# A hybrid-attention trunk layer on eight cores: attention, y stage and loads rewritten, the gates in one piece ahead of attention

## The chip, the cores and the metric

One Trainium2 chip, all eight NeuronCores, one launch. Each core handles a quarter of one of the two sequences (2048 tokens of 8192) with 256 tokens of halo on either side; the cores do not talk to each other. Inside a core five engines run their own instruction streams: TensorE (PE) multiplies, VectorE (DVE) and ScalarE (ACT) do elementwise work, GpSimd (POOL) does small scalar work and issues the loads that turn f32 into bf16, and SyncE (SP) issues the other loads and stores. Each engine takes its instructions strictly in program order and waits on semaphores. The metric is device time in microseconds of the slowest core, the median of several runs.

## What is computed

One residual layer. Shapes: tokens 2 x 8192, width 1024, 8 heads of 64 in each attention, hidden width 2816.

```
h = rms_norm(x, g1);  P = h @ w_in          # q_A k_A v_A q_B k_B v_B gate_A gate_B
A = neighbourhood_attention(norm(q_A), norm(k_A), v_A)   # 8 x 16 window on a 128 x 64 grid, bias
B = sliding_window_attention(norm(q_B), norm(k_B), v_B)  # +-128 tokens, 2 kv heads, sink, bias
y = sigmoid(gate_A) * (A @ w_branch_a) + sigmoid(gate_B) * (B @ w_branch_b)
x = x + y @ w_out
x = x + (silu(h2 @ w_gate) * (h2 @ w_up)) @ w_down       # h2 = rms_norm(x, g2)
```

## The kernel before

The program is written out by hand: what Python emits in order is what every engine runs in order, and each wait is placed explicitly (`W(engine, token)`). There is no scheduler. A core has 20 tiles of 128 tokens, 16 of its own and 4 of halo. It runs four stages.

**Projections.** For each tile `A_load` fetches x, `A_stat` squares it on ACT and takes the power -1/2 on POOL (L385), `A_scale` scales it on DVE (L394), `A_tx` transposes it on PE (L405), and ACT copies it to `hT`. `A_groups` then multiplies it with all columns of `w_in`: nine groups of eight matmuls (L438) for an own tile, four of them the gates g0 to g3, which ACT passes through a sigmoid (L476) and SP stores to `gts` in HBM. Of each q or k group ACT keeps a raw copy (L450) and a square (L456), DVE sums the square by head (L459); once a tile POOL takes one power of 26 columns (L488). One tile later `A_normalize` multiplies (L510) and `A_ttr` transposes (L529). `mid_hook` puts the normalisation of the tile before and the scaling of the tile after next into the middle of a tile's groups. The weights stay in SBUF as one block `Win`.

**Attention.** 128 slots, five for A and three for B a tile of queries. A slot is eight score matmuls of 128 keys by 128 queries (L669), one exponential of 1024 columns (L674), one product with a table of exponentiated biases (L684) and eight output matmuls of 65 columns (L702). Tables are loaded after the projections.

**The y stage.** A tile at a time: transpose the attention output (L815), multiply with the branch weights (L836, L839), combine with the gates loaded back from HBM (L847 to L852), transpose, multiply with `w_out` (L876), add x, store, normalise (L892 to L902), transpose. POOL issues the weights of the next stage here (L749, L752).

**Feed-forward.** Four quarters of 512 tokens: 22 pairs of gate and up groups (L989, L994), SiLU on ACT (L999), product on DVE (L1003), then 176 down matmuls (L1016).

Of the kernel before, what the change touches and what calls it, by code (L numbers as in the profile page):

```python
# [38 lines left out]
_HPERM_A = [0, 2, 4, 6, 1, 3, 5, 7]  # L39


def _cbA(h):
    return (h % 2) * 4 + h // 2


def tabA_index(t, j):
# [8 lines left out]
    return j


def tabB_index(t, j):
# [4 lines left out]
    return j


def _ext_rows(s, e):
    if s == 0 and e == 0:
        return 6
    if s == 0 and e == 1:
        return None  # L70
    if s == 3 and e == 18:
        return None
    if s == 3 and e == 19:
        return 120
    return 32 * s - 4 + 2 * e


def _build_tabA(rpb, s):
    out = np.full((15, 128, 8, 128), NEG, dtype=np.float32)
# [1 line left out]
    krl, kc = kl // 64, kl % 64
    ql = np.arange(128)
    qrl, qc = ql // 64, ql % 64
    ws = np.clip(qc - 8, 0, 48)
    colok = (kc[:, None] >= ws[None, :]) & (kc[:, None] < ws[None, :] + 16)
    dc = np.clip(kc[:, None] - qc[None, :], -15, 15) + 15
    reps = {}
    for t in range(16):
        for j in range(5):
            idx = tabA_index(t, j)  # L90
            if idx >= 5 or (t == 5):
                reps[idx] = (t, j)
    for idx, (t, j) in reps.items():
        k0 = _ext_rows(s, t + j)
        if k0 is None:
            continue
        q0 = 32 * s + 2 * t
        kr = k0 + krl
        qr = q0 + qrl
        rs = np.clip(qr - 4, 0, 120)  # L100
        rowok = (kr[:, None] >= rs[None, :]) & (kr[:, None] < rs[None, :] + 8)
        dr = kr[:, None] - qr[None, :] + 7
        ok = rowok & colok
        drc = np.clip(dr, 0, 14)
        vals = rpb[drc, dc, :]
        vals = np.where(ok[:, :, None], vals, np.float32(NEG))
# [975 lines left out]
```

How the kernel before makes its waits and increments, by code:

```python
    def inc(self, ins, dma=False):  # L133
        k = 16 if dma else 1
        ins.then_inc(self.sem, k)
        self.n += k
        return (self, self.n)
# [8 lines left out]
    def W(e, tok):  # L146
        if tok is None:
            return
        if isinstance(tok, list):
            for x in tok:
                W(e, x)
            return
        ev, val = tok
        key = (e, id(ev))
        if waited.get(key, 0) >= val:
            return
        waited[key] = val
        eng[e].wait_ge(ev.sem, val)
```

## Time and profile before

| | us |
|---|---|
| median of 3 runs (1158.58 to 1158.92) | 1158.89 |
| span of the profiled execution, slowest core | 1154.5 |
| spans of the eight cores | 1145.3 to 1154.5 |
| projections and gates, to the first attention matmul | 0 to 343.8 |
| attention | 343.8 to 519.5 |
| y stage | 519.5 to 692.5 |
| feed-forward and the last stores | 692.5 to 1154.5 |

The four stages follow each other, and nearly nothing of one runs beside another, so each can be read by itself: the busy time of an engine in a stage's window over the window's length says who sets the pace. The clock column is the granted TensorE clock as a share of full speed; its two levels are 1.2 and 2.4 GHz, so 0.64 over a stage is a mixture. A chain of waits goes back from the last instruction; a "<-DMA" in it means that an engine stood until a transfer had landed. An idle time counts only on the engine that sets the pace.

### The profile page before, as it was taken

How to read it: one execution, taken by the hardware profiler on the slowest of the kernel's cores; microseconds unless marked ns; L12 is line 12 of the kernel's file. 1: busy time of each engine (PE TensorE's matmuls, PEld its weight loads, DVE VectorE, ACT ScalarE, POOL GpSimd, SP SyncE). 2: the span in 40 equal slices, each digit the busy share in tenths (PEclk: the TensorE clock that was granted, in tenths of full speed). 3: DMA queues.
4: the chain of work that ended last, by engine and by line, in shares of the span. 5: the costliest groups of instructions: out<-in, count | busy, mean ns of one | idle time of the engine just before them, and what ended most of it. 6: DMA issues, size and time to landing. Idle time of an engine off the chain costs nothing.

```text
span 1154.5 us, 17781 instructions; the slowest of 8 cores (1145.3 to 1154.5 us)
## 1 busy us (share of the span) xinstructions
PE 1015.5 (88%) x6674; PEld 518.3 (45%) x6674; DVE 408.5 (35%) x639; ACT 436.0 (38%) x660; POOL 149.2 (13%) x151
## 2 busy tenths in 40 slices
PE   1479999999954878778988859999999999999998
PEld 0135455555433556554444424444444444444443
DVE  1114343344423777665666631111221111111211
ACT  2235566565536888982444331110111011101110
POOL 5312333323350000000111101000000000000000
PEclk9689999999975785658999989999999999999999
DMA  9982222221117820005999929903100310030002
GB/s 163 170 141 58 67 69 70 70 72 52 55 23 149 140 45 3 1 2 155 236 236 230 236 85 167 171 1 110 37 1 1 110 36 1 2 115 31 1 19 91
DMA packets 49219, 98.67 MB, mean 85 GB/s; under 512 B 4208, under 2 KB 29808, under 8 KB 48752
## 3 DMA queue, kind: packets, MB, share of 16 engines
q0 software_dynamic: 18048, 35.65, 19.8%
q1 hardware_dynamic: 31088, 61.88, 16.2%
q8 instruction: 55, 0.90, 0.3%
q14 instruction: 28, 0.23, 0.1%
HBM read 108.01 MB, written 25.17 MB: 115 GB/s over the span
## 4 chain that ended last, share of the span: by engine, by line
PE 70%; DMA 12%; DVE 5%; ACT 5%; issue 5%; POOL 1%; another core or an unknown queue 0%; DVEq 0%; SPq 0%; ACTq 0%; POOLq 0%
PE ps L438 21%; PE ps L989 13%; PE ps L994 13%; PE ps L1016 13%; DMA Win<-w_in 4%; ACT PR L674 4%; DMA gsh<-gts 3%; PE ps L876 2%; DMA out<-xt 2%; PE ps L702 2%; DVE PT L684 2%; PE ps L669 2%; PE ps L529 1%; DMA tabAsb<-tabA 1%; DVE xt L882 1%
## 5 line engine op out<-in xcount | busy, mean ns | idle before, releaser
L438 PE MATMUL ps<-Win,hT 128*128 128x512 bf16 (+1 forms) x1232 | 264.2, 376 | 29.5 <-DMA Win<-w_in 29.5
L438 PEld LDWEIGHTS ps<-Win,hT 128*128 128x128 bf16 x1232 | 121.6, 100 | 167.4 <-issue 44.4
L999 ACT ACTIVATE sgb<-ps 128x512 f32<-128x512 f32 x88 | 52.5, 597 | 361.2 <-PE ps L994 361.2
L989 PE MATMUL ps<-h2T,Wg 128*128 128x512 bf16 x704 | 168.0, 382 | 1.7 <-ACT h2T L914 1.7
L994 PE MATMUL ps<-h2T,Wu 128*128 128x512 bf16 x704 | 166.5, 379 | 0.0
L1016 PE MATMUL ps<-Wd,uT 128*128 128x512 bf16 x704 | 152.6, 379 | 0.0
L1003 DVE TENSOR_TENSOR uT<-ps,sgb 128x512 bf16<-128x512 f32 x88 | 60.9, 692 | 249.9 <-ACT sgb L999 249.9
L674 ACT ACTIVATE PR<-ps 128x1024 bf16<-128x1024 f32 x128 | 127.2, 1024 | 18.0 <-PE ps L669 15.7
L459 DVE TENSOR_REDUCE ssq<-sq 128x2 f32<-128x128 f32 (+1 forms) x70 | 40.8, 583 | 203.8 <-ACT sq L456 203.8
L989 PEld LDWEIGHTS ps<-h2T,Wg 128*128 128x128 bf16 x704 | 69.1, 98 | 85.8 <-issue 3.6
L994 PEld LDWEIGHTS ps<-h2T,Wu 128*128 128x128 bf16 x704 | 69.0, 98 | 83.6 <-issue 0.8
L1016 PEld LDWEIGHTS ps<-Wd,uT 128*128 128x128 bf16 x704 | 69.0, 98 | 83.0
L488 POOL TENSOR_TENSOR rstd<-rstd,mhalf 128x26 f32<-128x26 f32 x20 | 90.8, 4542 | 3.0
L684 DVE TENSOR_TENSOR PT<-PR,tabAsb 128x1024 bf16<-128x1024 bf16 x80 | 54.4, 689 | 37.3 <-ACT PR L674 32.7
L1023 DVE TENSOR_TENSOR x2t<-ps,x2t 128x1024 f32<-128x1024 f32 x16 | 19.6, 1225 | 131.8 <-PE ps L1016 131.8
L476 ACT ACTIVATE gsb<-ps 128x512 bf16<-128x512 f32 x64 | 38.2, 597 | 64.3 <-PE ps L438 64.3
L876 PE MATMUL ps<-Wout,yTb 128*128 128x512 bf16 x256 | 59.6, 387 | 0.0
L702 PE MATMUL ps<-VA,PT 128*128 128x65 bf16 x640 | 44.5, 228 | 15.8 <-DVE PT L684 14.2
L669 PE MATMUL ps<-QAT,KAT 64*128 64x128 bf16 x640 | 42.4, 271 | 14.9 <-ACT PR L674 13.3
L450 ACT ACTIVATE raw<-ps 128x128 f32<-128x128 f32 (+1 forms) x70 | 36.3, 518 | 50.6 <-PE ps L438 50.6
L702 PEld LDWEIGHTS ps<-VA,PT 128*128 128x128 bf16 x640 | 33.6, 118 | 31.1 <-issue 29.9
L836 PE MATMUL ps<-Wba,oTb 128*128 128x512 bf16 x128 | 33.8, 387 | 9.0 <-ACT oTb L824 9.0
(83 smaller groups left out, 823.3 us busy)
## 6 DMA issues: line engine op xcount, KB each, us to landing
xt<-xe SPq DMA_DIRECT2D x36, 512.0 KB, 5.0
Win<-w_in POOLq DMA_DIRECT2D x8, 1024.0 KB, 41.1
gts<-gsb SPq DMA_DIRECT2D x64, 128.0 KB, 1.7
gsh<-gts SPq DMA_DIRECT2D x32, 256.0 KB, 6.6
out<-xt SPq DMA_DIRECT2D x16, 512.0 KB, 6.0
x2t<-out SPq DMA_DIRECT2D x16, 512.0 KB, 3.7
out<-x2t SPq DMA_DIRECT2D x16, 512.0 KB, 2.7
Wg<-w_gate POOLq DMA_DIRECT2D x8, 704.0 KB, 8.6
```

The source lines that it names most:

```text
L438: ins = PE.matmul(pb[:, 0:w], lhsT=hT[b][:, c * 128:(c + 1) * 128], rhs=Win[:, c, a:bb], start=(c == 0), stop=(c == 7))
L488: tok_rstd[e] = ev_p.inc(POOL.tensor_tensor(out=rstd[par][:, 0:26], in0=rstd[par][:, 0:26], in1=mhalf[:, 0:26], op=ALU.pow))
L669: ins = PE.matmul(pS[:, cb * 128:(cb + 1) * 128], lhsT=lhsT, rhs=rhs, start=True, stop=True)
L674: tE = ev_exp.inc(ACT.activation(out=PR[n % 3][:], in_=pS, func=AF.Exp))
L684: tA = ev_add.inc(DVE.tensor_tensor(out=PT[n % 3][:], in0=PR[n % 3][:], in1=tb, op=ALU.mult))
L702: ins = PE.matmul(o_ap, lhsT=PT[n % 3][:, cb * 128:(cb + 1) * 128], rhs=rhs, start=(j == 0 and h % 4 == 0), stop=(j == nslot - 1 and h % 4 ...
L876: ins = PE.matmul(pX[:, c * 512:(c + 1) * 512], lhsT=yTb[b][:, k * 128:(k + 1) * 128], rhs=Wout[:, k, c * 512:(c + 1) * 512], start=(k == ...
L989: PE.matmul(pG, lhsT=Wg[:, c, j * 128:(j + 1) * 128], rhs=h2T[:, c, u * 512:(u + 1) * 512], start=(c == 0), stop=(c == 7))
L994: ins = PE.matmul(pU, lhsT=Wuj[:, c, jj * 128:(jj + 1) * 128], rhs=h2T[:, c, u * 512:(u + 1) * 512], start=(c == 0), stop=(c == 7))
L999: tsl = ev_silu.inc(ACT.activation(out=sgb[s][:], in_=pG, func=AF.Silu))
L1003: tu = ev_u.inc(DVE.tensor_tensor(out=uT[:, j, :], in0=pU, in1=sgb[s][:], op=ALU.mult))
L1016: ins = PE.matmul(pD[:, c * 512:(c + 1) * 512], lhsT=uT[:, j, i * 128:(i + 1) * 128], rhs=Wd[:, j, c * 512:(c + 1) * 512], start=(j == 0), ...
```

## The change

Every stage but the arithmetic of the feed-forward is rewritten.

- **Loads.** Weights are laid out on the host so that each piece is contiguous, in the order of use; there are more and smaller pieces (16 gate weights `wgr`, 8 `WY`, 22 `WGU`, 22 `WD`).
- **Projections** go by group instead of by tile: for four tiles at a time v, k and the narrow k/v group of B, then q of A and of B for all own tiles (58 and 32 steps). The raw copy is gone: the normalisation reads PSUM. POOL takes one power of 8 columns a group (2 for the narrow one). v goes through HBM (`vscr`) and comes back in the layout of the new attention. `hT` of all own tiles stays in SBUF.
- **Gates.** 64 groups (16 weight pieces by 4 quarters) with the weights stationary, so that the gates come out transposed; tanh on ACT, the halving to a sigmoid on POOL, a store to `gts`. All 64 stand in one loop ahead of the first attention unit.
- **Attention A.** 80 units: two halves of the heads, four blocks of 16 grid columns, ten steps of keys. A unit is four score matmuls of up to 192 queries, one exponential of up to 768 columns, one or two products, and every second unit 16 output matmuls and two transposes.
- **Attention B.** The same 48 slots, two score matmuls of 512 columns each; 24 slots ahead of the y stage, 24 inside it.
- **The y stage** is transposed: 32 steps Y (one 128-wide slice of y for 512 tokens, eight matmuls) and 32 steps X (half a tile of `w_out`), alternating. The sum of the two gated products is on POOL. No transposes of attention output or y.
- **Feed-forward** is as before, but waits for the first quarter of tokens only, and its weights are issued in the y stage and in its first quarter.

The core of the diff:

```diff
@@ projections
-        for gi, gname in enumerate(glist):
...
-    def mid_hook(i):
-        if i >= 1:
-            A_normalize(i - 1)
-        if i + 2 < NE:
-            A_scale(i + 2)
+    steps = []
+    for e0 in range(0, NE, 4):
+        for gname in ("vA", "kA", "kvB"):
+            for e in range(e0, e0 + 4):
+                if gname != "kvB" or 1 <= e <= 18:
+                    steps.append((e, gname))
+    n1a = len(steps)
+    for gname in ("qA", "qB"):
+        for e in range(2, 18):
+            steps.append((e, gname))
...
+    def x_advance():
...
+        x_scale(nonlocal_e)
+        x_tr(nonlocal_e)
+        if nonlocal_e + 3 < NE and nonlocal_e + 3 >= 4:
+            x_load(nonlocal_e + 3)
+        if nonlocal_e + 1 < NE:
+            x_stat(nonlocal_e + 1)
...
+    for n, (e, gname) in enumerate(steps):
+        while st["x"] <= min(e + 1, NE - 1):
+            x_advance()
+        if n < n1a and st["x"] < NE and n % 3 == 2:
+            x_advance()
+        r = group(e, gname)
...
+            if q[0] == n - 1 and q[1] is not None:
+                normalize(q[1])
+            if q[0] == n - 3 and q[1] is not None:
+                to_features(q[1])
@@ group
+        tr_ = ev_p.inc(POOL.tensor_tensor(out=rstd[s4][:, 0:nh], in0=rstd[s4][:, 0:nh],
+                                          in1=mhalf[:, 0:nh], op=ALU.pow))
@@ gates
+    def emit_gate(g):
+        q, u = g // 4, g % 4
...
+        if u == 0 and q + 3 < 16:
+            wg_load(q + 3)
...
+        for c in range(8):
+            ins = PE.matmul(bank(bk), lhsT=wgr[q % 4][:, c, :], rhs=hT[:, c, u * 512:(u + 1) * 512],
+                            start=(c == 0), stop=(c == 7))
...
+        tt_ = ev_th.inc(ACT.activation(out=th[i][:], in_=bank(bk), func=AF.Tanh, scale=0.5))
...
+        ts = ev_sg.inc(POOL.tensor_scalar(out=sg[i][:], in0=th[i][:], scalar1=0.5, scalar2=0.5,
+                                          op0=ALU.mult, op1=ALU.add))
...
+    for g in range(64):
+        emit_gate(g)
+    pvq = []
+    otq = []
+    for n in range(len(unitsA)):
+        emit_SA(n)
@@ y stage
+    seq = [("Y", 0, c) for c in range(8)]
+    for u in range(1, 4):
+        for c in range(8):
+            seq += [("Y", u, c), ("X", 4 * (u - 1) + c // 2, c % 2)]
+    seq += [("X", 12 + c // 2, c % 2) for c in range(8)]
...
+        if s == ("Y", 3, 7):
+            W("pool", tok_ylast)
+            for j in range(9, 21):
+                issue_gu(j)
```

How the order of instructions changes at three places. A row is line, operation, what is written and read with its buffer number, shape, and how many stand in a row.

**First place, PE in the projections of the middle tiles.** Before: `hb` are scaled tiles being transposed, `hT` tiles being multiplied, `qn` normalised q and k.

```order
L405 MATMUL ps<-ident_51,hb0_69 128x128 x8
L438 MATMUL ps<-Win_49,hT1_72 128x512 x64
L438 MATMUL ps<-Win_49,hT1_72 128x256 x8
L529 MATMUL ps<-ident_51,qn0_75 128x128 x13
L405 MATMUL ps<-ident_51,hb1_70 128x128 x8
```

Now, from the end of a four-tile block's k groups to its narrow groups (`WkA`, `WkvB` are weights, `hb` scaled tiles):

```order
L391 MATMUL ps<-WkA_68,hT_45 128x512 x16
L370 MATMUL ps<-ident_53,hb0_78 128x128 x8
L391 MATMUL ps<-WkA_68,hT_45 128x512 x16
L461 MATMUL ps<-ident_53,qn0_89 128x128 x4
L391 MATMUL ps<-WkvB_69,hT_45 128x256 x8
L461 MATMUL ps<-ident_53,qn1_90 128x128 x4
L370 MATMUL ps<-ident_53,hb1_79 128x128 x8
```

A tile's transposes (L370) used to stand behind 72 matmuls of the tile before; now they stand directly behind one or two groups, three steps apart.

DVE at the same place. Before (`ssq` sums of squares, `qn` normalised groups, `hb` a scaled tile):

```order
L459 TENSOR_REDUCE ssq1_80<-sq1_74 128x8
L459 TENSOR_REDUCE ssq1_80<-sq0_73 128x8
L510 TENSOR_TENSOR qn0_75<-raw0_66,rstd0_81 128x512 x2
L510 TENSOR_TENSOR qn0_75<-raw0_66,rstd0_81 128x2x4x64
L510 TENSOR_TENSOR qn0_75<-raw0_66,rstd0_81 128x128
L394 SCALAR_TENSOR_TENSOR hb1_70<-xt0_63,rsx_58,gvec_50 128x1024
L459 TENSOR_REDUCE ssq1_80<-sq1_74 128x8
L459 TENSOR_REDUCE ssq1_80<-sq0_73 128x2
```

Now:

```order
L426 TENSOR_REDUCE ssq1_93<-sq2_88 128x8
L445 TENSOR_TENSOR qn1_90<-ps,rstd0_96 128x512
L426 TENSOR_REDUCE ssq2_94<-sq0_86 128x8
L445 TENSOR_TENSOR qn2_91<-ps,rstd1_97 128x512
L426 TENSOR_REDUCE ssq3_95<-sq1_87 128x2
L445 TENSOR_TENSOR qn0_89<-ps,rstd2_98 128x512
L360 SCALAR_TENSOR_TENSOR hb1_79<-xt3_83,rsx_60,gvec_52 128x1024
```

The scaling of a tile (L394, now L360) used to have a whole tile of matmuls until its transposes; now it stands behind the sum of the last group and the normalisation of the one before it, and its transposes are PE's next instruction.

**Second place, PE between projections and attention.** Before, the last transposes and the first slots:

```order
L529 MATMUL ps<-ident_51,qn0_75 128x128 x5
L529 MATMUL ps<-ident_51,qn1_76 128x128 x4
L669 MATMUL ps<-QAT_43,KAT_44 128x128 x24
L702 MATMUL ps<-VA_45,PT0_93 128x65 x8
L669 MATMUL ps<-QAT_43,KAT_44 128x128 x8
```

Now, the last gate groups (`wgr` are gate weights, 32 matmuls are four groups) and the first units:

```order
L752 MATMUL ps<-hT_45,wgr2_76 128x512 x32
L752 MATMUL ps<-hT_45,wgr3_77 128x512 x32
L650 MATMUL ps<-QAT_43,KAT_50 128x64 x4
L650 MATMUL ps<-QAT_43,KAT_50 128x128 x4
L650 MATMUL ps<-QAT_43,KAT_50 128x192 x16
L700 MATMUL ps<-VA_51,PT1_102 128x65 x4
L700 MATMUL ps<-VA_51,PT2_103 128x65 x4
```

The gate matmuls have left the tiles (four of nine groups in each L438 row of the first place) and stand in 16 rows of 32 without a break; no gate stands between attention's units.

**Third place, POOL in the y stage.** Before, two weights of the stage, then the norm of a tile (`rs`) and one weight load, which go on alternating:

```order
L596 DMA Wbb_88<-w_bb 128x4x1024
L597 DMA Wout_89<-w_out 128x8x1024
L894 TENSOR_SCALAR rs2_60<-ssq2_59 128x1
L897 TENSOR_TENSOR rs2_60<-rs2_60,mhalf_56 128x1
L749 DMA Wg_97<-w_gate 128x2816
```

Now (`yT` is the sum of the gated products, `WGU` a weight load), the last of the 13 loads and what is behind them:

```order
L897 DMA WGU19_168<-w_gu 128x2048
L897 DMA WGU20_169<-w_gu 128x2048
L897 DMA WGU21_170<-w_gu 128x2048
L1050 TENSOR_SCALAR rs2_62<-ssq2_61 128x1
L1053 TENSOR_TENSOR rs2_62<-rs2_62,mhalf_58 128x1
```

Twelve such loads and one more stand between the last sum of y and the norm of the tile finished just then; before it was one load a tile.

## Rows read from the trace of the kernel before

**Rows 1.** The head of the page.
```profile
span 1154.5 us, 17781 instructions; the slowest of 8 cores (1145.3 to 1154.5 us)
```

**Rows 2.** Stages: window, length, busy of PE, PEld, DVE, ACT, POOL, clock, DMA.
```profile
0.00:343.80 343.80, 285.58 (x1619) 145.30 (x1619) 113.47 (x199) 171.90 (x342) 122.27 (x97) 0.94 0.38 83
343.80:519.50 175.70, 129.42 (x2048) 93.42 (x2048) 113.50 (x208) 145.24 (x150) 3.45 (x5) 0.64 0.33 58
519.50:692.50 173.00, 142.67 (x897) 72.68 (x898) 101.03 (x128) 65.01 (x80) 19.34 (x44) 0.95 0.75 196
692.50:1154.50 462.00, 457.83 (x2112) 206.94 (x2112) 80.46 (x104) 53.83 (x89) 4.18 (x5) 1.00 0.22 56
```

**Rows 3.** Chain of waits, pieces at full clock: start us, us, what ran.
```profile
663.63 0.46 PE ps L815 x8
...
703.12 1.73 PE ps L994 x8
```

**Rows 4.** Timeline of the start: start us, us, engine, line, operation, idle before.
```profile
20.84 3.36 PE L438 MATMUL ps<-Win,hT 128*128 128x512 bf16 x8 [3.28 <-DMA Win<-w_in]
```

**Rows 5.** Groups by line and shape: busy us, mean ns of one, idle before.
```profile
L456 ACT ACTIVATE sq<-ps 128x512 f32<-128x512 f32 x52 | 31.2, 600 | 0.0
L378 ACT ACTIVATE junk<-xt 128x1024 bf16<-128x1024 f32 x20 | 21.2, 1059 | 0.2 <-DMA xt<-xe 0.2
L410 ACT ACTIVATE hT<-ps 128x1024 bf16<-128x1024 bf16 x20 | 20.5, 1027 | 2.9 <-PE ps L405 2.9
...
L459 DVE TENSOR_REDUCE ssq<-sq 128x8 f32<-128x512 f32 x52 | 35.7, 686 | 177.5 <-ACT sq L456 177.5
L510 DVE TENSOR_TENSOR qn<-raw,rstd 128x512 bf16<-128x512 f32 x52 | 33.0, 684 | 4.6 <-POOL rstd L488 4.6
L394 DVE SCALAR_TENSOR_TENSOR hb<-xt,rsx,gvec 128x1024 bf16<-128x1024 f32 x20 | 25.6, 1278 | 10.5 <-POOL rsx L385 10.5
...
L488 POOL TENSOR_TENSOR rstd<-rstd,mhalf 128x26 f32<-128x26 f32 x20 | 90.8, 4542 | 3.0
L385 POOL TENSOR_TENSOR rsx<-rsx,mhalf 128x1 f32<-128x1 f32 x20 | 10.9, 547 | 3.0
L485 POOL TENSOR_SCALAR rstd<-ssq 128x26 f32<-128x26 f32 x20 | 6.3, 313 | 195.7 <-DVE ssq L459 195.7
L382 POOL TENSOR_SCALAR rsx<-ssqx 128x1 f32<-128x1 f32 x20 | 4.8, 239 | 16.5 <-ACT junk L378 15.0
```

**Rows 6.** Windows of PE around a wait: length, busy, clock, DMA share, GB/s.
```profile
72.00:74.00 2.00, 0.04 (x1) 1.00 1.11 181
74.00:76.00 2.00, 2.00 (x8) 0.76 0.93 176
76.00:78.00 2.00, 2.00 (x7) 0.50 0.55 92
```

**Rows 7.** Attention's groups by line and shape on ACT and DVE.
```profile
L674 ACT ACTIVATE PR<-ps 128x1024 bf16<-128x1024 f32 x128 | 127.2, 1024 | 18.0 <-PE ps L669 15.7
...
L684 DVE TENSOR_TENSOR PT<-PR,tabAsb 128x1024 bf16<-128x1024 bf16 x80 | 54.4, 689 | 37.3 <-ACT PR L674 32.7 <-PE ps L702 3.7
```

**Rows 8.** Timeline of attention's matmuls, around a fall of the clock.
```profile
432.39 0.42 PE L702 MATMUL ps<-VA,PT 128*128 128x65 bf16 x8
...
437.05 0.62 PE L702 MATMUL ps<-VA,PT 128*128 128x65 bf16 x8
437.60 0.61 PE L669 MATMUL ps<-QAT,KAT 64*128 64x128 bf16 x8
```

**Rows 9.** Chain of waits in the y stage.
```profile
562.95 8.06 DMA gsh<-gts
...
576.47 6.04 DMA out<-xt
```

**Rows 10.** Groups by line and shape in the y stage.
```profile
L902 DVE SCALAR_TENSOR_TENSOR h2b<-xt,rs,gvec 128x1024 bf16<-128x1024 f32 x16 | 20.6, 1284 | 39.6 <-POOL rs L897 39.6
...
L752 POOL DMA_DIRECT2D Wu<-w_up x4 | 3.1, 768 | 0.0
```

More of the change, by code:

```diff
@@ L66, in _ext_rows @@
[L66 to L75, printed above, removed]
 def _build_tabA(rpb, s):
-    out = np.full((15, 128, 8, 128), NEG, dtype=np.float32)
     kl = np.arange(128)
[L81 to L106, printed above, removed]
-        out[idx] = np.transpose(vals, (0, 2, 1))[:, _HPERM_A, :]
-    return np.ascontiguousarray(np.transpose(out, (1, 0, 2, 3)).reshape(128, 15 * 1024))
@@ L115, in _build_tabB @@
+    return np.ascontiguousarray(out.reshape(128, 6 * HS))
+def _build_tabB(t5):
+    out = np.full((3, 128, 8, 128), NEG, dtype=np.float32)
+    k = _TILE_ORDER[:, None]
+    q = _TILE_ORDER[None, :]
     for jb in range(3):
@@ L614, in build_program @@
[L614 to L624 removed]
+            ins = PE.transpose(out=pT[:, c * 128:(c + 1) * 128], in_=hb[e % 2][:, c * 128:(c + 1) * 128],
+                               identity=ident[:])
@@ new lines, in build_program @@
+    steps = []
[8 more added lines that the diff above has]
+            steps.append((e, gname))
+    x_stat(0)
+    x_stat(1)
+    x_scale(0)
+    x_tr(0)
+    first_of = {e: steps.index((e, "vA")) for e in range(NE)}
+    recs = []
+    tab_it = table_steps()
@@ new lines, in build_program @@
+    N = len(steps)
+    for n in range(N, N + 3):
+        for q in pending:
+            if q[0] == n - 1 and q[1] is not None:
+                normalize(q[1])
+            if q[0] == n - 3 and q[1] is not None:
+                to_features(q[1])
+    for _ in tab_it:
+        pass
+    end_1a = [tok_grp[(19, "vA")], tok_grp[(19, "kA")], tok_grp[(18, "kvB")], tok_hT[NE - 1], tok_vst[-1],
+              tok_vst[-2], tok_vst[-3], tok_a4[NE - 1]]
+    end_qA = tok_grp[(17, "qA")]
+    end_qB = tok_grp[(17, "qB")]
@@ new lines, in flush_B @@
+    def flush_B(bo):
+        for rec in bq["ot"]:
+            emit_OTB(rec[1])
+        bq["ot"] = []
+        for k in bq["pv"]:
+            rec = emit_PVB(k, bo)
+            if rec is not None:
+                emit_OTB(rec)
+        bq["pv"] = []
+    W("dve", end_A)
+    NB2 = 24
+    for n in range(NB2):
+        step_B(n, 2 * (n % 2), 4)
+        if n < 9:
+            issue_stage3(n)
+    flush_B(4)
+    issue_gu(0)
+    issue_gu(1)
+    W("pool", sg_free)
+    for j in range(2, 6):
+        issue_gu(j)
@@ L859, in B_ytr @@
[L859 to L877 removed]
+    ev_h2e = EV("h2e")
@@ L878, in B_x2mm, with emit_X @@
+    def emit_X(t_, half):
+        u, i = t_ // 4, t_ % 4
+        b = t_ % 3
+        bk = next_bank()
+        W("pe", [tok_yT[(u, c)] for c in range(8)])
+        W("pe", bank_tok[bk])
+        W("pe", tok_wy["out"])
+        for k in range(8):
+            ins = PE.matmul(bank(bk), lhsT=yT[u % 2][:, k, i * 128:(i + 1) * 128],
+                            rhs=Wout[:, k, half * 512:(half + 1) * 512], start=(k == 0), stop=(k == 7))
         tx_ = ev_x2mm.inc(ins)
-        yT_free[b] = tx_
+        if i == 3 and half == 1:
+            yT_free[u % 2] = tx_
```

1470 lines of the change are left out of this document (791 added, 679 removed).

## The prediction

> **What bounds the kernel now.** I read three views. First the stage table: busy time and granted clock in the four stages [rows 1, 2]. The projections with their gates take 343.8 us, of which TensorE (PE) works 285.6 at a clock of 0.94. Attention takes 175.7 us; there ScalarE (ACT) is busy 145.2 and the clock is 0.64. The y stage takes 173.0 us with PE busy 142.7. The feed-forward stage takes 462.0 us with PE busy 457.8 at 1.00. So two stages are PE's, attention is ACT's and partly PE's at half clock, and the y stage is PE's with holes. Second the chain of waits: eight matmuls of 512 columns cost 1.73 us at 2.4 GHz [rows 3], the price of nearly everything below. Third the durations of the small operations that stand between two matmul groups [rows 5], because the new projection code makes PE wait for them.
>
> The sum is made against the profiled execution, 1154.5 us of span; the median of the runs shown, 1158.9, is 4.4 us above it, and I add that at the end.
>
> **Projections without gates.** The first projection matmul waits for its weights until 20.8 us [rows 4]. The new loads are contiguous, but four x tiles and the gain stand beside the first of them, so I keep 20.8. PE's work of the first part (v, k and the narrow group of 20 tiles) is 40 groups of 1.73 and 18 of half that, 84.8 us, and 258 transposes at 0.46 per eight [rows 3], 14.8 us: 99.6 us.
>
> Into that come holes. A tile's scaling and its transposes are now issued directly before the next group, and in VectorE's (DVE's) queue the scaling stands behind the reduction of the group just finished and the normalisation of the one before it. Take a k group that ends at 0. ACT squares it (0.60), DVE reduces it (0.69): 1.5 us with hand-overs of about 0.1. The normalisation next in line needs GpSimd's (POOL's) power of the group before; eight columns cost 1.67 us between the rows of one column (0.55) and of 26 (4.54), and with the scalar step before it that is done at 2.0. Normalise 0.68, scale 1.28, and the transposes start at 4.15 us [rows 5]. PE has nothing in between. The same walk behind the narrow groups gives 4.95 and 4.4 us; behind a v group, which has no reduction, nothing. For four tiles that is 13.5 us. The copy and statistics of a tile (1.03 and 1.06 on ACT) are in these walks; behind the narrow groups they delay the squares by up to 1.5. Tiles 4 to 7 have one pair of tiles advanced back to back, 5.7 us more; the start costs 14.8 us; tiles 16 to 19 have no advance left. Sum: 14.8 + 19.2 + 13.5 + 13.5 = 61 us. The ends are 40 (each hole without the wait for POOL) and 75.
>
> After a hole of 3.2 us the trace shows the clock falling: 0.76, then 0.50 in the next two windows of two microseconds [rows 6]. About 4 us of PE work at 1.2 GHz costs 2 us each time; for ten holes 20 us. The ends are 0 and 99.6 (everything at half clock); I stay at the row. First part: 20.8 + 99.6 + 61 + 20 = 201 us.
>
> The 32 q groups have no tile to advance. PE needs 1.73 + 0.23 us each, but POOL needs 0.25 + 1.67 us and two hand-overs, 2.15 us: POOL sets the pace, 69 us. Before, one power of 26 columns (4.54) served a whole tile of nine matmul groups, and POOL never set the pace. Running sum 270 us.
>
> **The gates.** The first three gate weights stand behind the last power on POOL: 3.8 us after the last group, 0.77 to issue, then a landing. 8.06 us is the loaded row for 256 KB [rows 9], half of it my estimate for idle queues: a gap of 8.5 us. Then 64 groups of 1.73, 110.7 us, plus 2 us of cold clock. Tanh (0.60 on ACT, by the row of a 512-column activation) hides. POOL's halving of 512 columns has no row: below it stands DVE's 0.68, above it the slope between POOL's rows of one and 26 columns, 0.239 + 511 x 0.003 = 1.75 us [rows 5]. Even at the upper end 64 of them take 112 us beside 110.7. The Trainium skill's GPSIMD Engine Reference (3.1, Elementwise) measures 4497 ns for an add over 2048 columns; a quarter of it, 1.1 us, is my estimate by that page, inside these bounds, and the sum stays as it is; no run here shows it yet. Running sum 391 us. Before, the same 512 matmuls stood inside each tile and cost the same 110.7 us.
>
> **Attention A.** 80 units replace 80 slots, each up to 768 columns instead of 1024. A pass of ten units has 6144 columns. ACT: 0.18 us fixed and 0.82 ns a column, from 0.60 at 512 and 1.02 at 1024 [rows 5, 7], gives 6.8 us, and four evictions of the outputs 1.6: 8.4 us. DVE: 0.69 us per 1024 columns [rows 7] gives 4.1, twelve starts and four normalisations 4.0: 8.1 us. PE at half clock: 40 + 64 matmuls at 0.61 / 8 us [rows 8] and eight transposes give 8.9 us, at full clock 6. Eight passes: ACT 67, DVE 65, PE 71. Before, PE at half clock needed 1.23 us a slot and ACT 1.02 [rows 7, 8]. I take the largest, 71, and 5 us for hand-overs and the fill: 76 us. If DVE loses its rate on the strided tables it needs 98; the lower end is 67. Tables are now loaded and exponentiated during the projections, so the wait for them at the stage's front is gone. Running sum 467 us.
>
> **Attention B.** 24 of 48 slots stay ahead of the y stage: ACT 1.02 + 0.2 each and a fill of 3: 32 us. Running sum 499 us.
>
> **The y stage.** PE: 64 steps of 1.73 (110.7), 24 B slots of 0.8 (19), 14 sets of transposes (6.4): 136 us. The transposes of outputs and of y (256) are gone from this stage, and with them two evictions a tile. Holes: the first output product of each quarter waits for the last sum on POOL, 1 us four times; DVE waits for the norm chain (1.28 us for the scaling [rows 10]) once a tile, and SP still blocks on a landed store (6.04) before it issues gate loads (8.06) [rows 9], now with three steps of lead: 12 us together. One more hole: 13 weight loads at 0.77 us [rows 10], 10 us, stand on POOL between the last sum and the norm of tile 11. They start some 3 us after the last y product, and norm and scaling take 2 us more, while PE reaches that tile's transposes after about 8: a hole of 6 to 7, I take 6. Sum 158 us, against 173.0. Running sum 657 us.
>
> **Feed-forward.** The same 2112 matmuls. It can start after the first four tiles instead of all, and pays late transposes instead of the half-clock start: 460 us. Its weights come in 22 pieces at the same rate, in the order of use. Sum 1117; with 4.4, **1121 us**.
>
> **Rivals.** (1) The holes are shorter and the clock holds: POOL's power of eight columns near its one-column price, so that holes shrink to 45, q groups to 63 and cold time to 0. For it: the y stage keeps 0.95 with PE busy 82% [rows 2]. Against: a hole of 3.2 us is enough in [rows 6]. 1121 - 16 - 6 - 20 = 1079 us. (2) The other side: the projections' first part stays at 1.2 GHz, since a hole comes every 7 to 10 us and PE is busy about 60% there. For it: attention's clock of 0.64 with PE busy 74% [rows 2]. Price 99.6 - 20 = 80 us: 1201 us. It makes the kernel slower from the point where 58 of the 99.6 us are cold. (3) The dense piece is not dense: POOL's halving is dearer than both my bounds, say 2.7 us, so 64 of them take 173 us: +61, 1182 us. (4) A lower clock in the dense piece itself: 13/16 of full would make 110.7 into 136, 1146 us. Against it: the feed-forward stage, dense on all cores, has 1.00 [rows 2]. The Trainium skill's TensorE: Matmul & The Clock Gate (Seeing it yourself) warns of exactly this limit for dense matmuls on all cores of a die; by it the sum would be 1146, and the trace speaks against the page. (5) Nothing is gained or lost: against before my sum loses 47 us up to the last gate (391 for 343.8) and gains 68 in attention, 15 in the y stage and 2 behind it; holes larger by 36 us eat the rest: 1157 us.
>
> **How the numbers follow.** Forecast with its sizes somewhat off (about 1085 to 1150): 0.57. Rival 1: 0.20. Rival 2: 0.11. Rival 3: 0.05. Rival 4: 0.02. Rival 5: 0.05, split over the bound. Likeliest time 1121 us; the range 1066 to 1172 takes in rival 1 with margin, rival 5, attention with a slow DVE (+22) and larger holes (+14), and leaves out most of rivals 2 and 3. A measurement of this kernel tells about 0.2% from no change, so faster means below 1156.6: 0.57 + 0.20 + 0.02 + 0.02 = 0.81; same 0.03; slower 0.11 + 0.05 = 0.16.
>
> **What would show it.** In the profile after: PE's idle time before the tile transposes ended by DVE's scaling, near 61 us in all; the first gate matmul near 280 us and the last near 391; 64 groups at 1.73 us each; the first attention matmul directly behind; the y stage from about 499 to 657 with one hole of some 6 us near its end behind POOL's weight loads; the feed-forward stage at 460. Wrong would be a clock of 0.5 through the first 200 us, a POOL operation of over 1.73 us in the gate piece, or DVE products far above 0.6 us in attention.

## The result, and the profile after

The changed kernel takes 1226.78 us (median of three, 1225.98 to 1227.38) where the kernel before took 1158.89: a ratio of 1.057, interval 1.051 to 1.062. It is slower by 68 us; the prediction was 1121 us, and the range ended at 1172. The profiled execution has a span of 1225.7 us, all eight cores between 1218.2 and 1225.7. In some executions of several kernels here the cores of one die showed a lower granted clock and took longer, and the times and ratios below are those of the other executions, three of six in the last version.

The stage table of the kernel after, on its slowest core. Columns as in [rows 2]: window, length, then busy time of PE, PEld, DVE, ACT and POOL with their instructions, granted clock, DMA share, GB/s. The windows are the first part of the projections, the q groups, the gates, attention A, the 24 slots of B ahead of the y stage, the y stage in three pieces, the feed-forward stage in two.

```profile
24.00:211.00 187.00, 125.36 (x697) 69.62 (x698) 57.60 (x95) 79.80 (x165) 77.33 (x133) 0.81 0.41 89
211.00:285.60 74.60, 66.09 (x388) 30.74 (x386) 45.13 (x79) 48.10 (x78) 62.49 (x72) 0.95 0.30 79
285.60:397.80 112.20, 112.20 (x512) 50.31 (x512) 0.00 (x0) 37.62 (x63) 44.67 (x75) 0.99 0.46 106
397.80:488.20 90.40, 67.70 (x897) 48.29 (x896) 56.92 (x160) 60.36 (x112) 0.83 (x2) 0.52 0.05 11
488.20:546.30 58.10, 31.15 (x275) 16.36 (x274) 23.79 (x48) 29.63 (x33) 7.96 (x15) 0.50 0.91 168
546.30:676.00 129.70, 99.54 (x609) 44.20 (x610) 74.72 (x113) 41.06 (x51) 34.78 (x36) 0.84 0.30 98
676.00:716.00 40.00, 36.55 (x181) 16.44 (x179) 20.15 (x29) 9.29 (x13) 14.80 (x19) 0.93 0.71 191
716.00:757.40 41.40, 21.94 (x112) 9.91 (x110) 14.56 (x19) 8.55 (x13) 12.41 (x23) 0.82 0.90 181
757.40:767.00 9.60, 7.02 (x25) 2.72 (x26) 1.98 (x2) 3.81 (x5) 0.74 (x2) 0.68 1.04 225
767.00:1225.70 458.70, 454.53 (x2104) 206.05 (x2104) 79.75 (x103) 52.97 (x88) 11.70 (x22) 0.99 0.21 53
```

Set beside the stages of before in [rows 2]: to the last gate 397.8 for 343.8 (+54), attention up to the y stage 148.5 for 175.7 (-27), y stage 211.1 for 173.0 (+38), feed-forward 468.3 for 462.0 (+6): +71 us of span. Two stages are as a reader would wish: the gates, with PE busy in all of the 112.2 us, and the feed-forward stage. In attention no engine is busy all the time: PE 68 of 90 us in A, 31 of 58 in B, ACT 60 and 30. With no engine full, the time lies in the hand-overs and in PE's lower clock, 0.52 and 0.50. (The expectations of two runs below draw the line between gates and A at 396.2 and so have 110.6 and 92.1 us; the first matmul of A comes at 397.8.)

Four waits carry these stages. The waits that PE had, by stage: columns are engine, tile and line that waited, what released it, us in total, times, longest. First part of the projections:

```profile
PE ps L370 <- DVE hb L360: 60.5, 15, 5.1
```

Two of these 15 in the timeline (start, us, what ran, idle before), one behind a k group and one behind a narrow group:

```profile
95.21 1.01 PE L370 MATMUL ps<-ident,hb 128*128 128x128 bf16 x8 [4.34 <-DVE hb L360]
...
108.24 1.01 PE L370 MATMUL ps<-ident,hb 128*128 128x128 bf16 x8 [4.73 <-DVE hb L360]
```

Attention A:

```profile
PE ps L726 <- DVE ot L713: 18.4, 32, 1.0
PE ps L650 <- ACT PR L659: 3.2, 10, 0.9
```

The 24 slots of B ahead of the y stage, eight tiles:

```profile
PE ps L846 <- DVE otb L834: 18.2, 8, 2.7
PE ps L815 <- ACT QBT L850: 6.6, 7, 0.9
```

The end of the y stage and the first feed-forward matmuls:

```profile
PE ps L1184 <- DVE xt L1039: 12.9, 1, 12.9
PE ps L1074 <- DVE h2b L1063: 4.0, 1, 4.0
```

L370 is a tile's input transposes behind their scaling. L726 and L846 are the transposes of attention's outputs behind DVE's normalisation. In each of these three PE is told to transpose what DVE has just been given to do, with little or nothing in between.

One tile of B on PE in the timeline (start, us, what ran, idle before):

```profile
518.21 0.58 PE L846 MATMUL ps<-ident,otb 128*128 128x128 bf16 x4 [2.34 <-DVE otb L834]
519.74 0.60 PE L815 MATMUL ps<-VB,PTb 128*128 128x65 bf16 x8 [0.94 <-ACT QBT L850]
520.26 0.61 PE L791 MATMUL ps<-QBT,KBT 64*128 64x512 bf16 x2
520.81 0.62 PE L815 MATMUL ps<-VB,PTb 128*128 128x65 bf16 x8
521.36 0.61 PE L791 MATMUL ps<-QBT,KBT 64*128 64x512 bf16 x2
```

All of it at the lower level of the clock: 0.60 to 0.62 us for eight output matmuls, as in the late rows of [rows 8], where the upper level gives 0.42. The tile's transposes write into the same bank pair as its outputs, so the next tile's first output matmul waits for the normalisation (DVE), the transposes (PE) and the eviction (ACT) one after the other: 58.1 / 8 = 7.3 us a tile on average, of which ACT works 3.7 (three exponentials of 1.02 and an eviction of 0.60).

### The profile page after: what moved, and what is told of

It is laid out like the page before. It is cut to its first block, busy times and chain, and to the rows that moved or that the text cites. A ratio compares the mean times of both kernels' runs of the same rounds, so it can differ in the third digit from the quotient of the medians.

```text
span 1225.7 us, 17192 instructions; the slowest of 8 cores (1218.2 to 1225.7 us)
## 1 busy us (share of the span) xinstructions
PE 1027.4 (84%) x5810; PEld 497.3 (41%) x5810; DVE 377.3 (31%) x648; ACT 376.9 (31%) x626; POOL 271.7 (22%) x411
## 4 chain that ended last, share of the span: by engine, by line
PE 67%; issue 9%; DVE 7%; POOL 7%; ACT 5%; DMA 4%; DVEq 0%; ACTq 0%; POOLq 0%; SPq 0%
PE ps L1184 13%; PE ps L1187 13%; PE ps L1212 12%; PE ps L752 9%; PE ps L391 6%; POOL rstd L436 5%; PE ps L1031 3%; DMA xt<-xe 3%; PE ps L993 2%; PE ps L998 2%; ACT PRb L797 2%; PE ps L700 2%; DVE hb L360 1%; ACT PR L659 1%; PE ps L370 1%
## 5 line engine op out<-in xcount | busy, mean ns | idle before, releaser
L1184 PE MATMUL ps<-hT,WGU 128*128 128x512 bf16 x704 | 169.2, 384 | 12.9 <-DVE xt L1039 12.9
L1187 PE MATMUL ps<-hT,WGU 128*128 128x512 bf16 x704 | 167.6, 381 | 0.0
L1212 PE MATMUL ps<-WD,uT 128*128 128x512 bf16 x704 | 152.6, 379 | 0.0
L1196 DVE TENSOR_TENSOR uT<-ps,sgb 128x512 bf16<-128x512 f32 x88 | 60.8, 691 | 249.8 <-ACT sgb L1192 249.8
L752 PE MATMUL ps<-hT,wgr 128*128 128x512 bf16 x512 | 112.3, 383 | 3.3 <-DMA wgr<-w_gt 3.3
L1184 PEld LDWEIGHTS ps<-hT,WGU 128*128 128x128 bf16 x704 | 69.4, 99 | 97.8 <-issue 16.6
L1187 PEld LDWEIGHTS ps<-hT,WGU 128*128 128x128 bf16 x704 | 69.3, 98 | 84.4 <-issue 2.2
L436 POOL TENSOR_TENSOR rstd<-rstd,mhalf 128x8 f32<-128x8 f32 (+1 forms) x70 | 101.0, 1443 | 11.0 <-POOL rstd L432 0.9
L1212 PEld LDWEIGHTS ps<-WD,uT 128*128 128x128 bf16 x704 | 68.9, 98 | 83.1
L370 PE MATMUL ps<-ident,hb 128*128 128x128 bf16 x160 | 17.8, 280 | 78.0 <-DVE hb L360 76.8
L752 PEld LDWEIGHTS ps<-hT,wgr 128*128 128x128 bf16 x512 | 50.4, 99 | 65.0 <-issue 5.7
L1016 POOL TENSOR_TENSOR yT<-t1s,t2s 128x512 bf16<-128x512 f32 x32 | 42.2, 1323 | 131.7 <-DVE t2s L1010 131.6
L797 ACT ACTIVATE PRb<-ps 128x1024 bf16<-128x1024 f32 x48 | 48.9, 1021 | 71.3 <-PE ps L791 70.2
L1031 PE MATMUL ps<-Wout,yT 128*128 128x512 bf16 x256 | 66.5, 409 | 2.1 <-POOL yT L1016 2.1
L659 ACT ACTIVATE PR<-ps 128x768 bf16<-128x768 f32 (+2 forms) x80 | 50.3, 684 | 24.0 <-PE ps L650 23.1
```

Source lines behind the costliest of these rows:

```text
L436: tr_ = ev_p.inc(POOL.tensor_tensor(out=rstd[s4][:, 0:nh], in0=rstd[s4][:, 0:nh], in1=mhalf[:, 0:nh], op=ALU.pow))
L659: tE = ev_exp.inc(ACT.activation(out=PR[n % 3][:, 0:4 * nq].rearrange("p (b x) -> p b x", b=2), in_=bank(b0, 2).rearrange("p (b x) -> p b ...
L752: ins = PE.matmul(bank(bk), lhsT=wgr[q % 4][:, c, :], rhs=hT[:, c, u * 512:(u + 1) * 512], start=(c == 0), stop=(c == 7))
L797: tE = ev_exp.inc(ACT.activation(out=PRb[n % 2][:], in_=bank(b0, 2), func=AF.Exp))
L1016: tok_yT[(u, c)] = ev_ya.inc(POOL.tensor_tensor(out=yT[u % 2][:, c, :], in0=t1s[i][:], in1=t2s[i][:], op=ALU.add))
L1031: ins = PE.matmul(bank(bk), lhsT=yT[u % 2][:, k, i * 128:(i + 1) * 128], rhs=Wout[:, k, half * 512:(half + 1) * 512], start=(k == 0), stop ...
```

## Experiments: one cause at a time

Stretches below are from the first matmul of a stage to the first of the next, on the slowest core. Each run is set against the changed kernel. The kernel before ran beside the three groups of runs at 1160.2, 1163.8 and 1160.0 us, so ratios compare across groups better than times do.

**The gates back between the units of A.** This undoes the dense piece and nothing else.

```diff
-    for g in range(64):
-        emit_gate(g)
...
         emit_SA(n)
+        while ng < (n + 1) * 64 // 80:
+            emit_gate(ng)
+            ng += 1
```

> Edit: the 64 gate groups stand between the 80 units of attention A (four after every five units) instead of in one loop ahead of them; nothing else. Theory (A alone leaves PE at half clock and waiting on ACT and DVE; gate groups fill the waits and keep the clock up): gates and A together take 158 to 170 us instead of 110.6 + 92.1 = 202.7, granted clock above 0.9 there, total lower by 33 to 45 us, about 1188. Rival (PE's order makes each unit wait for ACT, which has the tanhs as well, so that the holes stay beside the gates): 195 to 205 us for both, total within 8 us of 1227.

Measured: 1181.63 us, ratio 1.019 (1.016 to 1.022): 45 us below the changed kernel. Gates and A together, and the B that follows (columns as in the stage table):

```profile
284.00:445.60 161.60, 158.04 (x1412) 77.29 (x1411) 60.85 (x170) 94.87 (x176) 46.15 (x78) 0.98 0.34 79
445.60:503.40 57.80, 30.38 (x273) 16.17 (x273) 23.81 (x48) 29.63 (x33) 7.97 (x15) 0.55 0.96 178
```

and all the waits of PE in the first of the two:

```profile
PE ps L752 <- DMA wgr<-w_gt: 2.1, 1, 2.1
PE ps L726 <- DVE ot L713: 0.9, 1, 0.9
PE ps L700 <- ACT QAT L731: 0.6, 1, 0.6
```

162 us instead of 202.6 (112.2 + 90.4). Of the 18.4 us of waiting for DVE's outputs 0.9 are left, since gate groups of 1.73 us now stand in PE's order between a quad's outputs and its transposes. And the clock is 0.98 instead of 0.52 in A, so that beside the gates' 112.2 us PE is busy 46 us (158.0 - 112.2) instead of 67.7. The 41 us are thus about half waits and half clock. That is the price of the dense piece: not in the gates, whose matmuls take 384 ns each here and 383 ahead of A, but in what A does without them. B behind it is unchanged at 57.8, which is a check on the comparison. The rival falls.

**Only the order of the transposes in A.** To part the wait from the clock, the gates stay ahead and each quad's transposes come one unit later.

```diff
-            otq.append((n + 2, emit_PVA(rec[1], rec[2])))
+            otq.append((n + 3, emit_PVA(rec[1], rec[2])))
...
+    emit_OTA(otq.pop(0)[1])
     for rec in pvq:
```

> Edit: in attention A the two output transposes of a quad come three units after its last score unit's output matmuls are given out instead of two, so behind the next quad's 16 output matmuls; gates and all else as in the changed kernel. Theory (of the 92 us of A, PE stands 17.7 in 30 waits for DVE's normalised output, by its own order; the rest is PE at 1.2 GHz): A falls to 74 to 80 us, total lower by 12 to 18 us, about 1212. Rival (ACT, 61 us busy, or the exponential to product chain takes the place of the wait): A stays above 86, total within 6 us of 1227.

Measured: 1220.41 us, ratio 1.051 (1.047 to 1.054), so some 7 us lower, with intervals that overlap. A on the slowest core, and its waits:

```profile
400.40:485.00 84.60, 69.20 (x897) 43.14 (x896) 55.54 (x160) 59.38 (x112) 0.87 (x2) 0.57 0.04 11
```

```profile
PE ps L700 <- ACT QAT L731: 8.1, 16, 0.7
PE ps L650 <- ACT PR L659: 5.4, 12, 0.9
PE ps L726 <- DVE ot L713: 0.8, 1, 0.8
```

A takes 84.6 us instead of 90.4. The wait for DVE went from 18.4 to 0.8, and 10 us of it came back as waits for ACT (3.2 to 13.5 us). Neither side had the size: the order is worth some 6 or 7 us of the 45 that the gates bring; the rest needs their work on PE and the clock that comes with it. The clock hardly moved on this core, 0.57; on the others it was 0.58 to 0.76 in the same window.

**Two output bank pairs in B.** Banks 6 and 7 are free after the gates.

```diff
-            rec = emit_PVB(k, bo)
+            rec = emit_PVB(k, bo if k >= NB2 else 4 + 2 * (slotsB[k][0] % 2))
```

> Edit: the 24 slots of attention B ahead of the y stage write their outputs into two pairs of banks in turn (4 and 5, 6 and 7) instead of one. Theory (one output pair holds the stage: the next tile's first output matmul waits for DVE's three steps, the transposes and ACT's eviction, 7.15 us a tile): the stretch of 58 us falls to 33 to 36, the limit of ACT (29.6 busy) and of PE at half clock (31); the total falls by 22 to 25 us, to about 1203. Rival (half clock on PE and hand-overs hold it, not the banks): the stretch keeps over 50 us, total at most 5 us lower.

Measured: 1218.64 us, ratio 1.051 (1.047 to 1.055), some 8 us lower, with intervals that overlap; the stretch takes 49.0 instead of 58.1 us. The waits say why it was so little:

```profile
PE ps L846 <- DVE otb L834: 18.3, 8, 2.7
```

The wait for ACT's eviction (6.6 us) no longer stands in the list, the wait for DVE's normalisation is the same to a tenth. That one was never the bank's: PE's order has the transposes one slot behind the outputs, and DVE has a product of 0.69 and three steps to do in that time. My theory was a third of the matter, and the rival, with over 50 us, was not right either.

**Two pairs, and the transposes two slots later.**

```diff
-                bq["ot"].append((n + 1, rec))
+                bq["ot"].append((n + (2 if k < NB2 else 1), rec))
```

> Edit: two output pairs in the first 24 slots of attention B as in the run with two pairs, and the output transposes of a tile two steps after its last output matmul instead of one. With two pairs alone the tile still took 6.1 us: PE stood 2.3 to 2.8 us before the transposes, whose place in PE's order is one step behind the product that DVE still has to normalise. Theory (PE's own order holds the tile once the banks do not): the stretch falls from about 50 to 33 to 37 us, total lower than the 1219.3 of the two pairs alone by 12 to 16 us, about 1205. Rival (PE at 1.2 GHz and ACT with 1.02 to 1.2 a slot hold it): still over 45 us, total within 4 us of 1219.

Measured: 1212.35 us, ratio 1.044 (1.037 to 1.050), 14 us lower, beside a kernel before that ran at 1163.8.

```profile
491.00:533.30 42.30, 30.07 (x273) 16.88 (x273) 23.29 (x48) 29.01 (x32) 7.96 (x15) 0.50 0.96 182
```

```profile
PE ps L846 <- DVE otb L834: 11.0, 8, 1.8
```

42 us instead of 58; the expectation was 33 to 37. The clock is 0.50 throughout. Of what remains, 30 us is matmuls at 1.2 GHz and 11 the same wait, shorter. What this stretch would take at 2.4 GHz with this order was not measured apart.

**All of B ahead of the y stage,** with the two edits above. Three weight pieces that POOL issued at the end of B now go out ahead of the y stage with it.

```diff
-    NB2 = 24
+    NB2 = 48
...
-    end_B = None
+    end_B = [tok_oB[15], (ev_pv, ev_pv.n)]
+    W("pool", end_B)
+    for j in range(6, 9):
+        issue_gu(j)
```

> Edit: all 48 slots of attention B ahead of the y stage, two output pairs, transposes two steps later; the y stage holds Y and X steps alone. Theory (B inside the y stage, with its one output pair, costs more than its 19 us of PE time because PE waits for DVE and ACT in each tile and the clock falls): the y stage falls from 211 to 155 to 165 us, B ahead takes about 70 instead of 58; total lower than after by 35 to 45 us, about 1187. Rival (the y stage is long because DVE and POOL do the combining of Y there, B or not): the y stage stays above 185 us, total not below 1205.

Measured: 1199.9 us, ratio 1.032 (1.026 to 1.039). B ahead, and a y stage of Y and X steps alone:

```profile
488.60:568.90 80.30, 55.90 (x546) 31.61 (x546) 46.17 (x96) 58.06 (x64) 7.99 (x15) 0.59 0.66 122
568.90:730.30 161.40, 126.62 (x624) 57.19 (x624) 79.69 (x111) 31.90 (x46) 60.34 (x78) 0.91 0.63 172
```

The y stage is as the theory has it: 161.4 instead of 211.1, so the 24 slots inside it cost 49.7 us, 2.1 a slot, where I had counted their PE time, 0.8. Ahead of it B took 80 and not 70, so the total is 27 us below the changed kernel and not 35 to 45. PE's longest waits inside the changed kernel's y stage, 546 to 676, are B's: the first and third rows are the same tile chain again, the second is output matmuls behind DVE's product with the table.

```profile
PE ps L846 <- DVE otb L834: 10.1, 7, 2.5
PE ps L815 <- DVE PTb L802: 9.4, 3, 3.1
PE ps L815 <- ACT QBT L850: 8.6, 4, 3.0
```

**The last weight pieces after the last X step.**

```diff
-        if s == ("Y", 3, 7):
-            W("pool", tok_ylast)
-            for j in range(9, 21):
-                issue_gu(j)
...
+    for j in range(9, 22):
+        issue_gu(j)
     tok_xlast = (ev_x2mm, ev_x2mm.n)
```

> Edit: the 13 feed-forward weight pieces that POOL issues right after the last Y step are issued after the last X step instead. Theory (these 13 MB crowd the store and the reload of an x tile, 13.45 and 10.39 us, and their issue holds POOL 7 us ahead of the norm of tile 11): the hole of 12.9 us before the residual add near the end and the one of 4.0 go; the total falls by 12 to 20 us, to about 1210. Rival (the weights are needed at that rate anyway, so the wait moves into the feed-forward stage): the y stage gets shorter by as much, but the feed-forward stage longer; total within 4 us of 1227.

Measured: 1209.69 us, ratio 1.043 (1.040 to 1.046), 17 us lower. What it removed is in the chain of waits of the changed kernel (start, us, what):

```profile
721.16 3.93 POOL WGU L897 x8
...
725.89 2.19 POOL WGU L897 x4
...
731.78 13.45 DMA out<-xt
745.35 10.39 DMA xt<-xe
```

POOL issues 13 pieces, then the store of a tile takes 13.45 us and the load into the same buffer 10.39, where the median store of this kind takes 3.8 and the median load 5.5 over the whole run (issue, how many, KB, median us to landing):

```profile
xt<-xe SPq DMA_DIRECT2D x36, 512.0 KB, 5.5
...
out<-xt SPq DMA_DIRECT2D x16, 512.0 KB, 3.8
```

In the experiment no transfer stands in that part of the chain, the wait of 4.0 us is gone, and at the place of the 12.9 us there are 3.4:

```profile
PE ps L1182 <- DVE xt L1039: 3.4, 1, 3.4
```

The first feed-forward matmul comes at 741.3 instead of 757.4, and the stage behind it takes 467 us (468 before the edit): the weights were not needed so early. The rival falls.

**The scaling of x two groups ahead.** In the projections DVE gets the next tile's scaling right after the step that transposed the tile before.

```diff
-        x_scale(nonlocal_e)
+        if nonlocal_e not in scaled:
+            x_scale(nonlocal_e)
...
+        if n < n1a and st["x"] < NE and (n < 3 or n % 3 == 2) and st["x"] not in scaled:
+            x_scale(st["x"])
+            scaled.add(st["x"])
```

> Edit: in the projections the scaling of the next x tile is given to DVE right after the step that transposed the tile before, two groups ahead of its own transposes, instead of directly ahead of them. Theory (the holes before the transposes, 60.5 us between 40 and 211, are DVE's queue order and nothing else): holes below 15 us in all, clock of the first part above 0.9, first q group near 160 instead of 211, total lower by 40 to 55 us, about 1180. Rival (POOL's powers, 1.31 us x 36, or DVE would set the pace at once): the first part keeps over 180 us, total at most 20 us lower.

Measured: 1184.93 us, ratio 1.022 (1.019 to 1.024), 42 us lower. Waits of PE in the first part:

```profile
PE ps L370 <- DVE hb L360: 24.2, 11, 5.1
PE ps L461 <- DVE qn L445: 11.7, 13, 1.9
```

The first part ends at 170 instead of 211 with a clock of 0.92 instead of 0.81. The holes did not fall below 15 us as expected: 24 stay, and the wait at the other transposes of the loop rose from 2.3 to 12. The gain is as large as expected all the same, since PE's busy time fell from 125 to 111 us with the clock. This is a cost that the prediction had counted; the run shows that it was real, and that nothing in the design needs it.

**Everything together.** The diffs shown for the gates between the units of A, the scaling ahead, the late weights, and the two pairs with later transposes in B, and no other edit.

> Edit: four changes together: gates between the units of attention A, the x scaling two groups ahead, the last 13 weight pieces after the last X step, two output pairs with later transposes in the first 24 slots of B. Theory (they act in four different stretches and add): 45 + 42 + 17 + about 20 us lower than 1226.8, so 1095 to 1110 us, faster than the kernel before by 4 to 6%. Rival (they cover for each other, so that the gain of one is taken back by the next stretch): 1120 us or more.

Measured: ratio 0.960 (0.952 to 0.968), median 1117.8 us, above what was expected and below the rival. Set against the kernel before of the first table the ratio gives 1112 us (1103 to 1122), and the single runs add up to 1226.8 - 45 - 42 - 17 - 14 = 1109: within that interval the four act in different stretches and add.

**Gates between the slots of B as well.** 32 gate groups in A, 32 in B (one on either side of a tile's output transposes), one bank pair, all 48 slots ahead of the y stage; scaling and weights as above.

```diff
...
         emit_SA(n)
+        while ng < (n + 1) * 32 // 80:
+            emit_gate(ng)
+            ng += 1
...
+        if n % 3 == 2:
+            emit_gate(stA["g"])
         emit_SB(n, b0, end_A)
         for rec in [x for x in bq["ot"] if x[0] <= n]:
             emit_OTB(rec[1])
+        if n % 3 == 2:
+            emit_gate(stA["g"] + 1)
+            stA["g"] += 2
```

> Edit: x scaling two groups ahead and the last 13 weight pieces late, as before; all 48 slots of B ahead of the y stage with one output pair; 32 of the 64 gate groups between the units of A, and 32 between the slots of B, two a tile, one on either side of the output transposes. Theory (a gate group covers the wait for DVE's normalisation or for ACT's eviction, and keeps the clock up): gates, A and B together 195 to 210 us, y stage about 145, total 1055 to 1080 us. Rival (PE's order stalls anyway, and the banks of B hold the tile at 7 us): B alone takes over 130 us, total above 1095.

Measured: ratio 0.956 (0.946 to 0.965), median 1111.2 us, well above the 1055 to 1080 expected. A with 32 gates takes 114.5 us, B with 32 gates 114.0. B, and PE's longest wait in the y stage behind it:

```profile
367.40:481.40 114.00, 91.95 (x801) 45.40 (x800) 48.88 (x96) 74.42 (x97) 29.39 (x48) 1.00 0.47 91
```

```profile
PE ps L1006 <- DVE t1s L1019: 23.9, 4, 14.6
```

The clock in B is 1.00 and PE 81% busy; 32 gate groups are 55 us of it, which leaves 59 us for the 48 slots, instead of 80 with two output pairs and no gates. 228 us for gates, A and B are more than the 195 to 210 expected; PE still stands 21 us in B, once a tile, for DVE's normalisation. The y stage took 168 and not 145: its first gate loads were issued only behind the last gate's store, and PE stood 14.6 us at once; the last version moves these loads.

**Two last versions.** The combined run with all of B ahead and A's later transposes:

> Edit: the four changes of the combined run, and besides all 48 slots of B ahead of the y stage with two output pairs, and the later transposes of A. Theory (B inside the y stage costs more than ahead of it, by 12 us in the pair of single runs): 1093 to 1106 us. Rival (the clock of the y stage is already up in the combined run, so that moving B gains nothing): 1108 to 1120 us.

Measured: ratio 0.948 (0.945 to 0.950), median 1100.3 us. And the version with gates everywhere, the first loads of the y stage earlier and A's later transposes:

```diff
         step_B(n, 2 * (n % 2), 4)
+        if 38 <= n < 44:
+            (gl_load if n < 41 else x2_load)((n - 38) % 3)
...
-    for k in range(3):
-        gl_load(k)
-    for t_ in range(3):
-        x2_load(t_)
```

> Edit: the run with gates between the units of A and of B, and besides the first three gate loads and x loads of the y stage issued between slots 38 and 44 of B instead of behind the last gate's store, and the later transposes of A. Theory (PE stood 14.6 us at the start of the y stage behind DVE, which waited for the first gate tile): the y stage falls from 168 to 150 to 156 us, total 1088 to 1102 us. Rival (the loads land no earlier because the weight pieces fill the queues): y stage above 163, total above 1105.

Measured: ratio 0.945 (0.941 to 0.948), median 1097.0 us. Its y stage, and then that of the version before it:

```profile
472.60:628.80 156.20, 126.30 (x624) 56.38 (x624) 79.24 (x111) 31.49 (x45) 55.39 (x69) 0.95 0.61 174
```

```profile
486.90:629.10 142.20, 121.13 (x612) 55.60 (x624) 79.22 (x111) 31.86 (x46) 53.27 (x65) 0.98 0.54 169
```

156 us, at the upper edge of what was expected, and 142. Both versions beat the kernel before by about 5%, with the same arithmetic and the same stages as the changed kernel; between them the runs don't tell. The redesign can be worth about 60 us; the changed kernel stands some 130 us above these two, by the order of its instructions (gates, scaling, weight loads, B and the output transposes) and, in the first of them, one output bank pair.

## Why the prediction was wrong, step by step

The profiled span is 109 us above the 1117 of the sum. By its own steps:

| step | predicted | measured | miss |
|---|---|---|---|
| to the last gate | 391 | 397.8 | +7 |
| attention A | 76 | 90.4 | +14 |
| B ahead of the y stage | 32 | 58.1 | +26 |
| y stage | 158 | 211.1 | +53 |
| feed-forward | 460 | 468.3 | +8 |

The 4.4 us added for the median were 1.1.

**Projections and gates: right by cause, and nearly in size.** 61 us of holes were predicted, 60.5 measured, and the walk through DVE's queue is in the trace: 4.34 us behind a k group for 4.15, 4.73 behind a narrow one for 4.4 to 4.95. PE's work was put at 99.6 at full clock and 20 for the cold time after holes; it was busy 125.4, and the first part ended at 211 instead of 201. The q groups took 3 us less: 74.6 us with the gap ahead of the gates, 77.5 predicted. Eight columns of POOL's power take 1.64 us, by the rows 1.67. The gates took 112.2 us, 1.75 a group, with a clock of 0.99, so rivals 3 and 4 (a dear halving on POOL, a lower clock in the dense piece) are out. POOL's halving costs 0.615 us, below both of my bounds, 0.68 and 1.75. The Trainium skill's GPSIMD Engine Reference (3.1, Elementwise) led me to an estimate of 1.1 us for 512 columns; that is for an add of two inputs, and the trace is somewhat above the page there: the add on L1016 takes 1.32.

```profile
L1016 POOL TENSOR_TENSOR yT<-t1s,t2s 128x512 bf16<-128x512 f32 x32 | 42.2, 1323 | 131.7 <-DVE t2s L1010 131.6
...
L767 POOL TENSOR_SCALAR sg<-th 128x512 bf16<-128x512 f32 x64 | 39.4, 615 | 71.2 <-ACT th L761 67.9
```

The limit of 13/16 on dense matmuls that the Trainium skill's TensorE: Matmul & The Clock Gate (Seeing it yourself) speaks of is not in this trace, with 0.99 in the two dense stages; two of the runs above do show it, in a place where rival 4 did not look (last section). Rival 2 (the first part at 1.2 GHz all through) is out too: 0.81.

**Attention A: the missing term is the wait for the transposes, 18.4 us.** PE's 71 us at half clock were near (67.7 busy), in part by luck: the score matmuls of up to 192 columns, priced like ones of 128 at 24.4 us, took 28.8, and the output matmuls some 34 for 39. ACT's 67 and DVE's 65 were high (60 and 57). The step that failed is "I take the largest, and 5 us for hand-overs": that lets the engines overlap as if each had a queue of its own work, while PE's order puts a quad's transposes only two short score units behind outputs that DVE still has to read, scale and write. The 5 us for hand-overs were 21.6: 18.4 here, 32 times 0.6, and 3.2 for ACT. Taking that wait out by order alone gave back only 6 us of it, since ACT came next. And I let the half clock stand as a fact of attention; the run with gates between the units shows that it is a result of the order.

**B: the step "ACT 1.02 + 0.2 each and a fill of 3".** I priced a stage by its busiest engine without walking one tile. The walk was there to be made, as I did for the projections: one bank pair for outputs and transposes, an order one slot deep, so normalisation, transposes and eviction in a row, 7.3 us a tile instead of 3.7 for ACT. Two pairs and a deeper order take 16 of the 26 us back; the 10 that are left are about the 12 us of waits that PE still has there. How much the lower clock adds to them was not measured apart.

**The y stage: two terms.** The 24 B slots inside were counted with PE's time, 19 us; without them the stage is 50 us shorter, which is some 30 of the 53 us. Part of it is the same tile chain (18.7 us), part the wait for DVE's products (9.4), and part PE's clock: in the whole stage PE was busy 158 us, for 136 in the sum. And of the 13 weight loads I counted POOL's 10 us of issue (6.97 measured) and a hole of 6 behind it (4.0 measured), but not what 13 pieces of weights do to the store and the load of an x tile that run beside them: 12.9 us more. The row was in my hands: [rows 9] has a store of 6.04 and a load of 8.06 us in a stage full of loads. PE stood 53 us in all where the sum had 22: 28 for B and 12.9 here, so the smaller holes were over-counted.

**Feed-forward: right but for the start:** 468.3 for 460, with 2.6 us of waiting for ACT behind late transposes and a clock of 0.68 in the first 10 us.

**The rivals.** None was the one that came. The slow side was put on rival 2, one mechanism in the projections, with 0.11; the other slow mechanisms that a rewritten attention and y stage can have (a wait in PE's own order at each tile) had no rival at all. A chance of 0.81 for faster rested on the stages where I summed engines and did not walk the order. The direction of the redesign was right, as the last two versions show, but the kernel as written was not it.

## What to carry to other kernels

Of each stage that is written anew, walk one tile along the engine that sets the pace, in that engine's own order, and ask at each instruction who has yet to finish what it reads, as long as engines run strictly in order: the sum of the busiest engine is a lower bound and nothing more, and here it was short by a factor of 1.8 in B. Dense work that waits for nobody is the filler for such an order: ahead of attention the 64 gate groups cost 112 us, and between its units, where their matmuls take as long (384 ns for 383), they took away over 40 us of another stage's waits and half clock. Bulk loads that nobody needs soon belong behind the last transfer that somebody waits for: here that gave 17 us.
